# A decoder layer on one core: units of the attention's half product placed anew, partial rows fetched by GpSimd

### What is the reference?

```python
o_nsa = ...                                  # attention, width 512
y_ssm, h_re, h_im = ssm_scan(u, h0_re, h0_im, p)
z = jax.nn.gelu(y_ssm) @ p['w_glu'] + p['b_glu']
za, zb = jnp.split(z, 2, axis=-1)
x = x + jnp.concatenate([o_nsa, za * jax.nn.sigmoid(zb)], axis=-1) @ p['w_out']    # 1024 x 1024
hu = rmsnorm(x, p['norm_ffn']) @ p['w_up']
hp = jnp.concatenate([hist, hu], axis=1)     # then conv(3), SiLU gate, w_down
```

### Which lines change?

- `wf` (weights of the attention half) and `wo` (of the second half) get three places each, not two.
- Ahead of the first unit GpSimd, not VectorE, splits blocks 2 and 3 of the attention output.
- Six units, not ten, stand ahead of the state-space outputs. One is done after each of two turned column blocks, six in pairs behind the blocks of the GLU, and ten, not six, at the end.
- The partial rows are fetched back by DMAs that GpSimd issues, not SyncE; the last rows are added in the feed-forward stage, in between the weights' low parts.
- The squares are summed by VectorE, not GpSimd.
- The history's rows are loaded before the end of the units and turned after d = 3, not d = 1.

```diff
-    FIRST, LATER_PAIRS, LAST_HALVES = 10, 3, 6
+    FIRST, PAIRS = 6, 3
 ...
     def ssm_sync(sp):
-        for d in range(2):
+        for d in range(3):
             load_wf(d)
 ...
+        sp.wait_ge(half_done, 3)
+        load_wf(3)
         sp.wait_ge(bus, 1)
         sp.dma_start(k.w_glu_sb[:]...).then_inc(w_in, 16)
 ...
+        store_partial(0)
+        sp.wait_ge(half_done, 6)
+        load_wf(4)
+        store_partial(1)
+        sp.wait_ge(tz_done, 1)
+        sp.wait_ge(y_ready, 4)
+        for d in range(4):
+            load_x(d)
+        sp.wait_ge(h_made, 2)
+        for n in range(3):
+            sp.dma_start(k.wo_raw[:, n], w_out_rows[:, 4:8, n * P:n * P + P]).then_inc(k.wo_in[n], 16)
+        for d in (2, 3):
+            sp.wait_ge(half_done, 3 * (d + 1))
+            load_wf(d + 3)
+            store_partial(d)
+        sp.wait_ge(glu_out, 4)
+        for z in range(2):
+            sp.dma_start(k.hist_rows[z][:], ...).then_inc(k.hist_in, 16)
+        sp.wait_ge(half_done, 15)
+        load_wf(7)
+        store_partial(4)
+        store_partial(5)
         sp.wait_ge(half_done, 3 * KD)
         for d in range(4, KD):
             load_x(d)
-        for d in range(4, 6):
-            load_partial(d)
 ...
     def ssm_tensor(pe):
-        halves_of(5, 7)
         pe.wait_ge(ys_kept, 2)
         for a in range(4):
             mm = pe.transpose(k.ps[:, 3, a * NB:a * NB + NB], ...)
         mm.then_inc(ys_turned, 1)
-        halves_of(7, 8)
+        halves_of(5, 6)
 ...
-        halves_of(8, FIRST)
         for n in range(2):
             pe.wait_ge(h_made, n + 1)
             states(n, 0)
 ...
             mm.then_inc(g_turned, 1)
-        halves_of(FIRST, FIRST + 2)
+            if x in (1, 3):
+                halves_of(FIRST + x // 2, FIRST + x // 2 + 1)
 ...
-            if b < LATER_PAIRS:
+            if b < PAIRS:
                 halves_of(FIRST + 2 + 2 * b, FIRST + 4 + 2 * b)
-        halves_of(3 * KD - LAST_HALVES, 3 * KD)
+        halves_of(FIRST + 2 + 2 * PAIRS, 3 * KD)
 ...
     def ssm_gpsimd(pool):
+        def fetch_partial(d):
+            if d == 0:
+                pool.wait_ge(ends_made, 1)
+            else:
+                pool.wait_ge(k.xs_ready, d)
+            pool.wait_ge(part_out, 16 * (d + 1))
+            pool.dma_start(k.part_back[:], partials[d]).then_inc(part_in, 16)
 ...
         pool.memset(k.TZ[:], 0.0).then_inc(zeroed, 1)
+        for a in (2, 3):
+            pool.wait_ge(att_upper, a + 1)
+            pool.tensor_tensor(k.mix_rest[:, a], k.mixT[:, a], k.att_up[:, a].bitcast(F32), ALU.subtract).then_inc(att_low, 1)
         wf_low(0)
+        wf_low(1)
 ...
+        wf_low(4)
+        fetch_partial(0)
+        add_partial(0)
+        fetch_partial(1)
+        wf_low(5)
+        add_partial(1)
+        fetch_partial(2)
+        wf_low(6)
+        wo_low(0)
+        add_partial(2)
+        fetch_partial(3)
+        wo_low(1)
         add_partial(3)
-        for d in range(4, KD):
-            add_partial(d)
+        fetch_partial(4)
+        wf_low(7)
 ...
     def ssm_scalar(act):
         for a in range(4):
             act.activation(k.att_up[:, a], k.mixT[:, a], ACT.Copy).then_inc(att_upper, 1)
-            if a in (0, 2):
-                wf_high(a // 2)
+        for d in range(3):
+            wf_high(d)
         keep_halves(0, 3)
 ...
# the feed-forward stage
# SyncE
-            sp.wait_ge(k.glu_out, 4)
-            for z in range(2):
-                sp.dma_start(k.hist_rows[z][:], ...).then_inc(hist_in, 16)
             for d in range(KD):
                 if d >= 1:
-                    if d + 1 < KD:
+                    if d + 2 < KD:
                         sp.wait_ge(o_product, d)
-                        load_wo(d + 1)
+                        load_wo(d + 2)
# TensorE
                 mm.then_inc(o_product, 1)
-                if d == 1:
+                if d == 3:
                     pe.wait_ge(hist_in, 32)
 ...
# ScalarE
             for d in range(KD):
-                if d == 1:
+                if d == 3:
                     for z in range(2):
                         act.wait_ge(hist_turned, z + 1)
 ...
# GpSimd
             for d in range(KD):
                 if 2 <= d:
                     wo_low(d)
-                    pool.wait_ge(squared, d)
-                    if d >= 3:
-                        pool.wait_ge(pooled, d - 2)
-                    pool.tensor_tensor(k.sq_all[:], k.sq_all[:], k.sq_one[:], ALU.add).then_inc(pooled, 1)
+                if d == 2:
+                    k.front.add_partial(4)
+                    k.front.fetch_partial(5)
+                    k.front.add_partial(5)
+                if d == 3:
+                    k.front.add_partial(6)
+                    k.front.add_partial(7)
                 if d == 5:
                     w_sums(0)
# VectorE
                 dve.tensor_tensor(k.added_row[:]..., k.ps..., k.xs[d][:]..., ALU.add).then_inc(o_added, 1)
+                if 1 <= d < KD - 1:
+                    dve.wait_ge(squared, d + 1)
+                    if d >= 2:
+                        dve.wait_ge(pooled, d - 1)
+                    dve.tensor_tensor(k.sq_all[:], k.sq_all[:], k.sq_one[:], ALU.add).then_inc(pooled, 1)
```

More of the change, by code:

```diff
@@ L1822, in plan_ssm @@
     k.att_up, o = at("att_up", [P, 4, TOK], F32R, 9216)
[L1823 to L1826, removed]
+    wf_places = (4992, o, o + 4096)
+    k.wf_rest = [at(f"wf_rest{n}", [P, 4, P], F32R, place)[0] for n, place in enumerate(wf_places)]
+    k.wf_raw = [at(f"wf_raw{n}", [P, 4, P], F32, place)[0] for n, place in enumerate(wf_places)]
+    k.wf_up = [at(f"wf_up{n}", [P, 4, P], F32R, place + 2048)[0] for n, place in enumerate(wf_places)]
+    k.partial, o = at("partial", [P, 2, TOK], F32, o + 8192)
     assert o <= k.off_mix, o
-    k.wo_rest, _ = at("wo_rest", [P, 2, 4, P], F32R, k.off_decay + 1024)
-    k.wo_raw, o = at("wo_raw", [P, 2, 4, P], F32, k.off_decay + 1024)
-    k.wo_up, o = at("wo_up", [P, 2, 4, P], F32R, o)
+    k.wo_rest, _ = at("wo_rest", [P, 3, 4, P], F32R, k.off_decay + 1024)
+    k.wo_raw, o = at("wo_raw", [P, 3, 4, P], F32, k.off_decay + 1024)
+    k.wo_up, o = at("wo_up", [P, 3, 4, P], F32R, o)
     k.sig, o = at("sig", [P, 2, TOK], F32, o)
@@ L1854, in stage_ssm @@
     t_turned, t_kept_act, t_kept_dve = [nc.alloc_semaphore(n) for n in ("t_turned", "t_kept_act", "t_kept_dve")]
-    att_upper, att_split = nc.alloc_semaphore("att_upper"), nc.alloc_semaphore("att_split")
-    wf_in, wf_upper, wf_split = [nc.alloc_semaphore(f"wf_in{n}") for n in range(2)], nc.alloc_semaphore("wf_upper"), nc.alloc_semaphore("wf_split")
+    att_upper, att_split, att_low = nc.alloc_semaphore("att_upper"), nc.alloc_semaphore("att_split"), nc.alloc_semaphore("att_low")
+    wf_in, wf_upper, wf_split = [nc.alloc_semaphore(f"wf_in{n}") for n in range(3)], nc.alloc_semaphore("wf_upper"), nc.alloc_semaphore("wf_split")
     half_done, part_kept, part_out = nc.alloc_semaphore("half_done"), nc.alloc_semaphore("part_kept"), nc.alloc_semaphore("part_out")
@@ L1860, in stage_ssm @@
     k.m_upper, k.m_split = nc.alloc_semaphore("m_upper"), nc.alloc_semaphore("m_split")
-    k.wo_in, k.wo_upper, k.wo_split = [nc.alloc_semaphore(f"wo_in{n}") for n in range(2)], nc.alloc_semaphore("wo_upper"), nc.alloc_semaphore("wo_split")
+    k.wo_in, k.wo_upper, k.wo_split = [nc.alloc_semaphore(f"wo_in{n}") for n in range(3)], nc.alloc_semaphore("wo_upper"), nc.alloc_semaphore("wo_split")
     k.xs_ready = nc.alloc_semaphore("xs_ready")
+    k.hist_in = nc.alloc_semaphore("hist_in")
     partials = nc.dram_tensor("partials", (6, P, TOK), F32, kind="Internal").ap()
@@ L1916, in half_bank @@
             return 4 + u % 4
-        return (3, 7)[u % 2] if u >= FIRST + 2 else 6 + u % 2
+        return (3, 7)[u % 2] if u >= FIRST + 2 else 4 + u % 2
     nc.clear_and_free_semaphores(k.attend_sems)
+    k.front = Net()
     def ssm_sync(sp):
         def load_wf(d):
-            sp.dma_start(k.wf_raw[:, d % 2], w_out_rows[:, 0:4, d * P:d * P + P]).then_inc(wf_in[d % 2], 16)
+            sp.dma_start(k.wf_raw[d % 3][:], w_out_rows[:, 0:4, d * P:d * P + P]).then_inc(wf_in[d % 3], 16)
         def load_x(d):
             sp.dma_start(k.xs[d][:], k.x_kept[:, d * TOK:(d + 1) * TOK]).then_inc(xs_in[d], 16)
[L1927 to L1931, removed]
-        for d in range(2):
+        for d in range(3):
             load_wf(d)
@@ L1944, in ssm_sync, with store_partial @@
             sp.dma_start(k.TZ[GC * s:GC * s + GC, :, (CH - 1 - s) * GC:], kk[:, :, 0:(s + 1) * GC]).then_inc(tz_in, 16)
+        def store_partial(d):
+            sp.wait_ge(part_kept, 3 * (d + 1))
+            if d:
+                sp.wait_ge(part_out, 16 * d)
+            sp.dma_start(partials[d], k.partial[:, d % 2]).then_inc(part_out, 16)
+        sp.wait_ge(half_done, 3)
+        load_wf(3)
         sp.wait_ge(bus, 1)
@@ L1947, in ssm_sync @@
                      ).then_inc(w_in, 16)
[L1948 to L1967, removed]
```

(89 more changed lines are left out.)

### Where does the old version spend its time?

The page is one execution under the profiler, slowest core; times in us unless marked ns, Lnnn a source line. Parts: engine busy times, 40 slices in busy tenths (PEclk is TensorE's granted clock), DMA queues, the critical chain, the costliest instruction groups (busy, mean ns, idle before and its releaser), DMA issues. The chain is left out here.

```text
span 1786.2 us, 29867 instructions
## 1 busy us (share of the span) xinstructions
PE 1614.1 (90%) x11958; PEld 1435.3 (80%) x11958; DVE 1165.0 (65%) x1658; ACT 667.0 (37%) x1103; POOL 905.5 (51%) x657
## 2 busy tenths in 40 slices
PE   7998999789988998879987889999999997898997
PEld 7997999655555545468986889999999997898997
DVE  4894257765544434193212699899999998878865
ACT  6222046554434443322224433333334335433321
POOL 2212100412231211123127788888888888989983
PEclk9999979799989998978998899999999998999997
DMA  7435345113242334561334112222222222344212
GB/s 258 102 113 167 137 189 190 57 47 99 94 161 76 98 118 156 183 162 37 122 125 130 60 48 74 83 82 72 76 81 73 73 78 99 123 132 131 96 48 95
DMA packets 141328, 194.08 MB, mean 109 GB/s; under 512 B 19690, under 2 KB 114450, under 8 KB 139088
## 3 DMA queue, kind: packets, MB, share of 16 engines
q1 hardware_dynamic: 127340, 131.44, 23.5%
q0 software_dynamic: 13200, 60.30, 9.9%
q10 hardware_dynamic: 652, 0.43, 0.1%
HBM read 152.65 MB, written 43.86 MB: 110 GB/s over the span
## 5 line engine op out<-in xcount | busy, mean ns | idle before, releaser
L2931 POOL TENSOR_TENSOR w_rest<-w_raw,w_up 128x1024 fp32r<-128x1024 f32 x88 | 215.1, 2475 | 2.3 <-ACT w_up L2761 0.7
L2627 PE MATMUL ps<-s_up,w_up 128*128 128x258 f32 x704 | 145.8, 289 | 20.4 <-DVE hu L3075 15.1
L3118 DVE SCALAR_TENSOR_TENSOR cv<-hu,ccol,cv 128x1024 f32<-128x1024 f32 x88 | 157.5, 1790 | 0.8
L2924 POOL TENSOR_TENSOR w_raw<-w_raw 128x512 f32<-128x512 f32 x88 | 151.1, 1717 | 13.6 <-DMA w_raw<-in_w_up 8.4
L1577 POOL DMA_INDIRECT unit<-in_cache_kv_sel,rows x64 | 60.9, 951 | 184.2 <-PE ps L1358 97.7
L2723 PE MATMUL ps<-g_up,wd_up 128*128 128x258 f32 x616 | 131.4, 296 | 23.4 <-DVE acc L3176 10.9
L2806 ACT ACTIVATE cv<-hu,ccol 128x1032 f32<-128x1032 f32 x44 | 55.1, 1253 | 240.6 <-DVE hu L3104 240.6
L3003 POOL TENSOR_TENSOR wd_rest<-wd_raw,wd_up 128x256 fp32r<-128x256 f32 (+2 forms) x120 | 141.9, 1215 | 4.3 <-ACT wd_up L2836 2.6
L2627 PE MATMUL ps<-s_rest,w_up 128*128 128x258 f32 x704 | 142.5, 284 | 0.0
L2627 PE MATMUL ps<-s_up,w_rest 128*128 128x258 f32 x704 | 142.3, 284 | 0.0
L1673 DVE TENSOR_REDUCE top<-ps 128x1 f32<-128x384 f32 (+4 forms) x124 | 71.2, 585 | 108.1 <-PE ps L1256 63.9
(11 more groups left out here) (542 smaller groups left out, 4454.2 us busy)
## 6 DMA issues: line engine op xcount, KB each, us to landing
w_raw<-in_w_up SPq DMA_DIRECT2D x44, 512.0 KB, 4.1
g_kept<-cv SPq DMA_DIRECT2D x22, 516.0 KB, 3.1
g_raw<-g_kept SPq DMA_DIRECT2D x22, 516.0 KB, 5.5
wd_raw<-in_w_down SPq DMA_DIRECT2D x88, 128.0 KB, 2.6
unit<-in_cache_kv_win POOLq DMA_DIRECT2D x16, 512.0 KB, 3.6
x_kept<-xT SPq DMA_DIRECT2D x1, 4128.0 KB, 13.2
xs<-x_kept SPq DMA_DIRECT2D x8, 516.0 KB, 6.9
x_kept_again<-added_row SPq DMA_DIRECT2D x8, 516.0 KB, 3.0
```

The lines of the kernel that those rows point to most:

```text
L2627: mm = pe.matmul(k.ps[:, bank + c, 0:HQ], ws[f % 2][:, w, a, :], xs[block][:, a, c * HQ:(c + 1) * HQ], start=(block in OPENS and a == 0 an ...
L2924: pool.tensor_tensor(raw(o), raw(a), raw(b), op).then_inc(w_sum, 1)
L2931: pool.tensor_tensor(group(k.w_rest[f % 2], g), group(k.w_raw[f % 2], g), group(k.w_up[f % 2], g).bitcast(F32), ALU.subtract).then_inc(w_s ...
L3118: dve.scalar_tensor_tensor(k.cv[:, z, 0:SEQ], hu[:, z, 1 - n:SEQ + 1 - n], w, k.cv[:, z, 0:SEQ], ALU.mult, ALU.add)
```

### How fast was the old version?

| | |
|---|---|
| median of 3 runs | 1791.15 us (1788.62 to 1795.25) |
| the profiled execution, its own time | 1787.99 us |
| its span | 1786.2 us |
| mean granted TensorE clock | 0.947 |
| TensorE busy | 1614.1 us, 90% |
| VectorE busy | 1165.0 us, 65% |
| GpSimd busy | 905.5 us, 51% |
| ScalarE busy | 667.0 us, 37% |
| DMA, mean | 109 GB/s |

### What was expected?

TensorE was taken as the limit whenever fed, its time between 778 and 995 us being products plus a few waits. Savings of 8 to 10 and about 12 us, together about 21, gave 1791 - 20 = 1771 us, range 1762 to 1785.

### What happened to the run time?

The kernel now needs 1.4% less time.

The changed kernel takes 1767.31 us (median of 4 runs, 1764.12 to 1769.65) against 1792.79 us of the kernel before on the same chip: a ratio of 0.9859, 95% interval 0.9832 to 0.9886, or 25 us less. The forecast was 1771 us, in a range of 1762 to 1785. The profiled execution took 1764.12 us, its span is 1762.4 us, and the mean granted clock is 0.952.

What follows compares the result with a forecast made beforehand.

Steps and rivals of the forecast that it cites:

- the part up to the second half: Half-unit stage, ahead of the second-half product: waits of TensorE removed and fewer half-clock matmuls, in sum 8 to 10 us less.
- the 8.89 us wait marked with the history's rows: Second-half product: TensorE's 8.89 us wait for the history's rows goes, since they are loaded early and turned after d = 3.
- about 3 us of the half-clock stretch behind that wait: Second-half product, behind the history wait: part of the stretch at granted clock 0.52 goes, about 3 us.
- the 7.55 us wait before d = 6: Second-half product: without the squares on GpSimd and with the third place, this wait shrinks to perhaps 3 us.
- a new wait of about 4 us before d = 3: Second-half product: GpSimd's fetch and two additions of 2.35 us between low parts of d = 2 and 3 add about 4 us.
- the 4.26 us wait for ScalarE: Half-unit stage: with three places ScalarE's copy comes ahead of the weight load, so TensorE's 4.26 us wait goes.
- the wait between turned column blocks: Half-unit stage: the next row's 2.05 us wait, and its like for the next column block, are filled by a unit.
- The new wait ahead of the turning of ys: Half-unit stage: a new wait of some 1.5 us appears where two units stood as filler.
- moving two splits from VectorE to GpSimd: Ahead of the first unit: two of four splits go to GpSimd, so VectorE's products begin about 2 us earlier.
- fewer half-clock matmuls: Half-unit stage: fewer stops of TensorE also mean fewer matmuls at the half clock; no separate size given.
- nothing changes from 1010 us on: Kernel from 1010 us to its end: no change in time claimed.
- The strongest way to the other side: GpSimd's fetch, add, low-part chain, fetches 8 us or more: waits at d = 3, 5, 6, 7, half clock kept; near 1797 us.

### Why the forecast came out right, and which of its steps did not

The main cause of the 25 us is that TensorE waits less between the end of the attention and the first blocks of the feed-forward stage. By the trace this part is 23.0 us shorter: 19.3 us less waiting and 3.6 us less busy time. It is 4.7 us up to the first half unit, 8.9 us through units, state space and GLU, 5.9 us in the second half of the output projection, and 3.5 us in the tail behind it. Single parts put back show the largest shares. With the squares summed by GpSimd again the kernel took 1775.0 us, a ratio to before of 0.9913 (0.9894 to 0.9933) instead of 0.9859 (0.9832 to 0.9886), and 9.9 us were back in the trace. With the weights of attention block 2 late again the ratio was 0.9918 and the wait behind them cost 3.75 us. With the weights of the second half one block later the ratio was 0.9895, whose interval overlaps the changed kernel's, and 5.8 us were back in the trace. In the second half traces with the same code differ by up to 2.5 us, so of these shares that much is uncertain; they overlap and do not add up.

The forecast was 20 us less (1771 us), some 5 us short. Its total is closer than its terms: it had 8 to 10 us for the part up to the second half, where 13.6 us came, 12 us for the second half, where 5.9 us came, and nothing for the tail, where 3.5 us came. That these errors cancelled is luck.

- **Forecast: the 8.89 us wait marked with the history's rows goes because the rows are loaded early, 9 to 12 us with its half-clock stretch.** The wait went, but not for this reason; this step failed. With the history alone loaded early and turned after d = 3, the kernel took the same time, 1.0003 of before (0.9991 to 1.0015), and TensorE waited 15.54 us at the same place for something else. In the kernel before, SyncE's queue stood for 11.3 us at the last two fetches of partial rows, and the weights of d = 2 were issued behind them, at 935.50 us. ScalarE's copy of them ended at 942.99, and GpSimd, which had two additions to do first, began their low part at 945.03. The row named the history for the instruction that waited until 940.76; the next product could not start before 946.28 anyhow, and the 4.87 us of turning filled most of that time. In the changed kernel the weights of d = 2 are issued at 823 us, nearly 100 us ahead of their product. Two of the changes each cure this nearly alone. From the begin of d = 0 to that of d = 2 it took 26.02 us before and 11.86 us in the changed kernel; with the fetches issued by SyncE again, which stood at them for 12.21 us, but with three places for the weights, it took 11.92 us; with the weights one block later, but the fetches on GpSimd, 13.70 us. What the later additions are worth alone was not tried; they held the low part by 2 us at most.
- **Forecast: about 3 us of the half-clock stretch behind that wait go too.** This failed. The granted clock of the second half was 0.86 before and 0.87 after, and TensorE's busy time in it rose from 53.28 to 55.36 us. The new wait before d = 3 was followed by 6.05 us at a granted clock of 0.50.
- **Forecast: the 7.55 us wait before d = 6 shrinks to about 3 us, as GpSimd loses the squares and the weights come sooner.** It shrank further, to 1.92 us, and with the squares back on GpSimd it was 7.77 us. The third place was not needed for it: with the weights one block later it was 1.78 us. But the forecast left out the next block: before d = 7 the wait grew from 0.84 to 3.34 us, and to 5.9 us in three other kernels with the same code there. GpSimd reached the low part for d = 7 only behind the low parts of the up-projection's weights, for which it had waited 4.87 us for ScalarE's copy. With the weights one block later this wait was 9.23 us, and that is where the third place pays.
- **Forecast: a new wait of about 4 us before d = 3, for GpSimd's chain of addition, fetch, addition and low part.** Right in kind, too small: 5.97 us, and 6.5 to 7.6 us in two other kernels with the same code. It is the largest wait left in this part. With this, the wait before d = 7 and no clock gained, the second half brought 5.9 us, not 12.
- **Forecast: the 4.26 us wait for ScalarE, which stood behind a weight load, goes.** Right. With block 2's weights late again, 3.84 us of it came back and the stretch grew by 3.75 us.
- **Forecast: the wait between turned column blocks is filled, and its like for the next block.** The first, 2.05 us, fell to 0.16 us; the second stayed at 1.58 us, for the unit was placed only behind blocks 1 and 3. The new wait ahead of the turning of ys was 0.74 us, not 1.5. The new order of the units was not tried alone.
- **Forecast: moving two splits from VectorE to GpSimd lets the first unit start 2 us earlier.** The start came 4.7 us earlier, and most of it by another mechanism. With all four splits on VectorE it was still 3.8 us earlier than before. Before, three of VectorE's splits ran beside GpSimd's copy of `decay` and its low parts and took 2.35 us each; with the new orders on ScalarE and GpSimd, GpSimd began later and they took 1.17 us each. That GpSimd's work is what doubled them is read from the times of the same operation, not from a run that moves this work alone. The Trainium skill, "SBUF — State Buffer", section "SBUF: two separate sides", says that a VectorE operation with two SBUF inputs and a GpSimd operation that reads SBUF exclude each other for whole instructions; the 2.35 us beside GpSimd's copy, against 1.17 us alone, agree with it.
- **What the shorter wait did to the clock.** Before, TensorE stood 7.01 us ahead of the first unit, the granted clock in the first three units was 0.74, and their first matmuls ran at 1.2 GHz; they took 7.53 us. After a wait of 2.28 us the clock stayed at 1.00, 2.4 GHz, and they took 5.72 us. The forecast allowed for fewer half-clock matmuls in words only. This 1.8 us is part of the 8.9 us.
- **Forecast: nothing changes from 1010 us on, and the tail was not in the sum.** This missed 3.5 us. In the kernel before, GpSimd began the first large difference (`s_raw`) 5.5 us into the tail (998.76 less 993.30), just ahead of VectorE's `second_rest`, which then took 5.65 us, and TensorE waited 2.77 us for it. In the changed kernel GpSimd began it 1.3 us into the tail (977.12 less 975.80), `second_rest` took 1.22 us, and the wait was 0.30 us. With the squares back on GpSimd the tail was 32.05 us again.
- **The strongest way to the other side, 1797 us,** needed fetches of 8 us or more on GpSimd's chain and long waits at d = 3, 5, 6 and 7. The fetch at d = 3 took 4.6 us from issue to the addition (923.27 to 927.87), and 3.9 to 5.8 us in four other kernels. The Trainium skill, "DMA: Bandwidth & Descriptors", section "Anatomy of one DMA — SWDGE (gpsimd) path", gives about 2 us plus the bytes over 436 GB/s; for 516 KB that is an estimate of 3.2 us. The measured times are longer, and they decide.

### What carries over to other kernels?

When a wait names one releaser, look at what the very next instruction on that engine waited for, and when that was ready: if it was ready later than the first, removing the first buys little until the second goes too. Work on an engine that is half idle is not free when it sits in a chain: six additions of 2.4 us on GpSimd, 51% busy, cost 7 to 10 us, because they stood ahead of weights that TensorE needed next. A wait taken out ahead of one block can come back ahead of the next, so forecast both: here the wait before d = 6 fell by 5.6 us and the one before d = 7 grew by 2.5. Compare the duration of one operation with its own duration elsewhere before moving it to another engine: splits that take 2.35 instead of 1.17 us are likely held up by a neighbour, and with the neighbour's work later they took 1.17 us here.

### What did the runs show of the hardware?

- A VectorE subtraction of 128 x 1032 elements, float32, with both inputs in SBUF took 1.17 to 1.23 us alone and 2.35 us on average beside GpSimd's copy and subtraction. It took 5.65 us where GpSimd had begun an operation of 5.08 us shortly before it. A GpSimd low part of 128 x 512 elements took 1.27 us alone and 2.24 us beside VectorE.
- Ahead of the first unit, a stop of TensorE of 2.28 or 3.17 us left the granted clock at 1.00; one of 7.01 us was followed by three units at a mean of 0.74. The length of the stop alone does not settle it: the first 3.5 us of d = 6 in the changed kernel, behind a stop of 1.92 us, had a granted clock of 0.51.
- The same fetch of 516 KB, issued by GpSimd at the same point of the program, took from 3.9 to 5.8 us until its reader started, in five kernels, one of which also adds squares on GpSimd there. The second half took 67.0 to 69.5 us in the three of them with the same code in it, so the single profile of the changed kernel may show its short side.
- A DMA issue held GpSimd for 0.58 us, and 0.30 us of idle time stood ahead of it.
